# Prefix keys, values and states computed inside the S5 recurrence, with four output groups of a step ahead of the prefix tiles

**Trace summary.** How to read it: one execution, slowest core, us unless ns; L and a number is a source line. 1 busy time by engine, 2 the same in 40 slices (tenths; PEclk the granted TensorE clock), 3 DMA queues, 4 the chain that set the end, 5 groups by cost and what they waited for, 6 DMA issues and landing times.

```text
span 2115.8 us, 32511 instructions; the slowest of 8 cores (2104.5 to 2115.8 us)
## 1 busy us (share of the span) xinstructions
PE 1844.4 (87%) x12048; PEld 1011.2 (48%) x12048; DVE 847.3 (40%) x1558; ACT 461.0 (22%) x1086; POOL 274.0 (13%) x267
## 2 busy tenths in 40 slices
PE   1789333497999998979999999999999999999997
PEld 1456222243444444434554554555455455545653
DVE  6488588732535353522515113211411221131127
ACT  3454521131424342411310000000000000000114
POOL 3002000000313131211010120121021012101100
PEclk9999566699999999989999999999999999999999
DMA  9752004635657477457174983598099539728604
GB/s 216 162 164 89 12 2 80 91 93 116 103 111 104 105 109 151 95 163 93 20 107 54 139 121 39 87 120 113 1 127 117 76 52 147 101 20 119 61 14 166
DMA packets 307641, 204.24 MB, mean 97 GB/s; under 512 B 219296, under 2 KB 278560, under 8 KB 303776
## 3 DMA queue, kind: packets, MB, share of 16 engines
q0 software_dynamic: 258688, 104.87, 42.6%
q1 hardware_dynamic: 48800, 97.31, 14.9%
HBM read 279.19 MB, written 27.82 MB: 145 GB/s over the span
## 4 chain that ended last, share of the span: by engine, by line
PE 55%; ACT 0%; issue 0%; DVE 0%; DVEq 0%; ACTq 0%
PE ps L1375 32%; PE ps L1399 16%; PE ps L1352 6%; PE ps L244 0%; PE ps L1388 0%; DVE actT L1440 0%; ACT sil L1490 0%; ACT sqs L1497 0%; DVEq L1297 0%; ACT mixT L276 0%; ACT small L1504 0%; DVE small L1463 0%; DVE small L1466 0%; DVEq L1439 0%; ACTq L1489 0%
## 5 line engine op out<-in xcount | busy, mean ns | idle before, releaser
L1375 PE MATMUL ps<-mixT,wgu 128*128 128x384 bf16 x4224 | 689.0, 326 | 1.5 <-ACT mixT L276 1.3
L1375 PEld LDWEIGHTS ps<-mixT,wgu 128*128 128x128 bf16 x4224 | 413.1, 98 | 275.9 <-issue 1.8
L1399 PE MATMUL ps<-w,actT 128*128 128x512 bf16 x1584 | 342.8, 379 | 9.6 <-DVE actT L1440 9.6
L1440 DVE TENSOR_TENSOR actT<-sil,ps 128x384 bf16<-128x384 f32 x132 | 73.2, 555 | 598.1 <-ACT sil L1490 598.1
L1409 DVE TENSOR_TENSOR xn<-xn,ps 128x512 f32<-128x512 f32 x252 | 171.9, 687 | 260.7 <-PE ps L1399 177.3
L1490 ACT ACTIVATE sil<-ps 128x384 f32<-128x384 f32 x132 | 64.8, 491 | 908.2 <-PE ps L1375 908.2
L1399 PEld LDWEIGHTS ps<-w,actT 128*128 128x128 bf16 x1584 | 154.5, 98 | 197.3 <-issue 11.8
L1326 POOL DMA_DIRECT2D wgu<-w_f x88 | 101.0, 1153 | 596.7 <-PE ps L1375 533.2
L1026 PE MATMUL ps<-wkv,hTp 128*128 128x512 bf16 x512 | 117.4, 384 | 24.3 <-DMA hTp<-hT_d 12.2
L360 PE MATMUL ps<-ring,wblk 128*128 128x384 bf16 (+1 forms) x768 | 124.7, 323 | 15.6 <-DMA wblk<-w_in 13.6
L1039 PE MATMUL ps<-wqg,hTo 128*128 128x512 bf16 x576 | 136.5, 382 | 0.0
(11 more groups left out here) (210 smaller groups left out, 1565.3 us busy)
## 6 DMA issues: line engine op xcount, KB each, us to landing
wgu<-w_f POOLq DMA_DIRECT2D x88, 512.0 KB, 8.5
w<-w_f POOLq DMA_DIRECT2D x11, 2048.0 KB, 17.3
xa<-xs SPq DMA_DIRECT2D x17, 1024.0 KB, 8.2
hTp<-hT_d SPq DMA_DIRECT2D x32, 512.0 KB, 4.9
xn<-xs SPq DMA_DIRECT2D x9, 1024.0 KB, 9.0
y<-yo SPq DMA_DIRECT2D x18, 512.0 KB, 2.7
hT_d<-ring SPq DMA_DIRECT2D x17, 512.0 KB, 7.6
wqg<-w_in POOLq DMA_DIRECT2D x8, 1024.0 KB, 11.8
```

The lines of the kernel that those rows point to most:

```text
L1375: ins = pe.matmul(ps[pb + x][:, 0:cn], wgu[fc % 3][:, k, x, :], h2T[:, k, c0:c0 + cn], start=(k == 0), stop=(k == 15))
L1399: ins = pe.matmul(ps[4 + cb][:], actT[k][:, ri * 128:(ri + 1) * 128], w2[:, k, cb * 512:(cb + 1) * 512], start=(k == 0), stop=(k == G - 1))
L1440: v.tensor_tensor(out=actT[fi][:, c0:c0 + cn], in0=sil[n % 2][:], in1=ps[(n % 2) * 2 + 1][:, 0:cn], op=ALU.mult).then_inc(s_act, 1)
```

**Timings so far.**

| | us |
|---|---|
| median of 3 runs | 2123.81 (2123.35 to 2128.29) |
| profiled execution, its own time | 2117.44 |
| its span, slowest core | 2115.8 |
| spans of the 8 cores | 2104.5 to 2115.8 |
| TensorE busy | 1844.4 (87%) |
| VectorE busy | 847.3 (40%) |
| ScalarE busy | 461.0 (22%) |

**Computes.**

```python
h = rms_norm(x, norm_mix)
u, q, k, v, g = split(h @ w_in)                    # 2048 -> 5 x 1024
s5_out, s5_re, s5_im = s5_mixer(u, ...)            # diagonal complex recurrence over positions,
                                                   # y = Re(C x) + D*u, gelu, gate by sigmoid(y @ w_glu)
def step(r, (qc, kc, vc)):                         # retention, chunks of 128, per head
    scores = (qc @ kc.T) * mask
    o = scores @ vc + (qc @ r) * q_decay
    r_new = r * chunk_decay + (kc * k_decay).T @ vc
x = x + concat([s5_out, ret_out]) @ w_out          # ret_out = silu(g) * group_norm(o) * w
x = x + (silu(h2 @ gate) * (h2 @ up)) @ w_ffn_out  # h2 = rms_norm(x)
```

**Patch.** The k and v projections, the rotary and the state products of the 32 prefix tiles (4 pairs of heads of 8 tiles) move from the retention stage into the S5 recurrence. Step 0 holds tiles 0 to 9, step 1 tiles 10 to 19, step 2 tiles 20 to 28, step 3 tiles 29 to 31 (`XFROM`). In a step four output groups come first, then four prefix tiles, then the last two output groups, then the other prefix tiles. The state products gather in `ps[7]`, a pair's sum is kept as two bf16 parts (`Rhi`, `Rlo`), and the retention stage starts each pair by adding both back into `ps[7]` (`seed`). The output groups have one PSUM bank in place of two; `ps[5]` and `ps[6]` hold the projections. VectorE rotates prefix tiles at fixed places between the operations of steps 1 to 3. On ScalarE the angle tables (`E8s`, `E8c`) come ahead of the `Kop` evictions. Weights are loaded in halves of 1,024 rows, and the own tiles' `hTo` are loaded in the S5 gate. The retention stage runs 9 tiles a pair.

```diff
+        XPAIR = [1, 2, 3, 0]
+        XSLOT = [(4, 5, 6, 4)[i] if i < 4 else i % 2 if i < 16 else i % 4 for i in range(32)]
+        XFROM = [0, 10, 20, 29, 32]
 # SyncE
-                sp.wait_ge(s_y, 12)
-                for n in range(4):
-                    sp.dma_start(out=hTp[n][:], in_=hT_d[n]).then_inc(s_hTp[n], 16)
+                for n in range(32):
+                    if n in (1, 2):
+                        sp.wait_ge(s_si, 8)
+                    elif n == 3:
+                        sp.wait_ge(x_p, 1)
+                    elif n in (4, 5):
+                        sp.wait_ge(s_y, 6)
+                    elif n in (18, 19):
+                        sp.wait_ge(s_y, 12)
+                    elif n:
+                        sp.wait_ge(x_p, n - 1 if n < 18 else n - 3)
+                    sp.dma_start(out=hTx[XSLOT[n]][:], in_=hT_d[n % 8]).then_inc(s_hTx[XSLOT[n]], 16)
+                    if n >= 3:
+                        sp.wait_ge(xd_k, n - 2)
+                    sp.dma_start(out=xtab[n % 3][:], in_=rotd[n % 8]).then_inc(s_xtab[n % 3], 16)
 # GpSimd
+                g.wait_ge(s_si, 4)
+                load_half(g, xw[0], s_kvw[1], XPAIR[0], 0, 0)
...
+                g.wait_ge(x_p, 3)
+                load_half(g, xw[1], s_kvw[0], XPAIR[1], 0, 0)
+                g.wait_ge(s_y, 6)
+                load_half(g, xw[1], s_kvw[0], XPAIR[1], 0, 1)
+                g.wait_ge(x_p, 8)
+                load_half(g, xw[2], s_kvw[1], XPAIR[2], 0, 0)
                 g.wait_ge(s_y, 12)
+                load_half(g, xw[2], s_kvw[1], XPAIR[2], 0, 1)
+                g.wait_ge(x_p, 16)
+                for half in range(2):
+                    load_half(g, xw[3], s_kvw[0], XPAIR[3], 0, half)
 # TensorE
+                def pre_tile(n):
+                    pi, t = divmod(n, 8)
+                    if t == 0:
+                        pe.wait_ge(s_kvw[(pi + 1) % 2], 64 * (pi // 2 + 1))
+                    if n >= 2:
+                        pe.wait_ge(xa_k, n - 1)
+                        pe.wait_ge(xa_v, n - 1)
+                    pe.wait_ge(s_hTx[XSLOT[n]], 16 * XUSE[n])
+                    for k in range(16):
+                        ins = pe.matmul(ps[5 + n % 2][:], hTx[XSLOT[n]][:, k, :], xw[pi][k // 8][:, k % 8, :],
+                                        start=(k == 0), stop=(k == 15))
+                    ins.then_inc(x_p, 1)
+                    if n:
+                        pre_state(n - 1)
...
                 for cp in range(4):
-                    if cp < 3:
-                        state_in(cp + 1, 0)
-                        state_in(cp + 1, 1)
-                    out(cp)
+                    n = XFROM[cp]
+                    more = cp < 2
+                    if more:
+                        state_in(cp + 2, 0, 0)
+                    for g in range(4):
+                        out(cp, g)
+                    for i in range(n, min(n + 4, XFROM[cp + 1])):
+                        pre_tile(i)
+                    if more:
+                        state_in(cp + 2, 0, 1)
+                    out(cp, 4)
+                    if more:
+                        state_in(cp + 2, 1, 0)
+                    out(cp, 5)
+                    for i in range(n + 4, XFROM[cp + 1]):
+                        pre_tile(i)
+                    if more:
+                        state_in(cp + 2, 1, 1)
+                pre_state(31)
 # VectorE
+                def pre_rotate(upto):
+                    while kd.n < upto:
+                        n = kd.n
...
+                        v.wait_ge(xa_k, n + 1)
+                        v.wait_ge(s_xtab[n % 3], 16 * (n // 3 + 1))
+                        if n >= 2:
+                            v.wait_ge(x_s, n - 1)
...
+                        kd.on(v.tensor_tensor(out=xkh[n % 2][:], in0=xrA[:], in1=xrB[:], op=ALU.add))
 # retention, TensorE
+                def seed(hp):
+                    if hp:
+                        pe.wait_ge(a_R, 9 * hp)
+                    pe.matmul(ps[7][:, 0:256], ident[:], Rhi[:, (hp - 1) % 4, :], start=True, stop=False, skip_group_check=True)
+                    pe.matmul(ps[7][:, 0:256], ident[:], Rlo[:, (hp - 1) % 4, :], start=False, stop=False,
+                              skip_group_check=True).then_inc(p_kv, 1)
...
-                    ahead = lead(n)
-                    if ahead:
-                        kv_proj(ahead[0])
+                    if real(p) and p % NR == 0:
+                        seed(p // NR)
+                    if n + 1 < NTIL:
+                        kv_proj(n + 1)
```

More of the change, by code:

```diff
@@ L171, in build @@
         diag = sb("diag", [128, 8, 2, 128], BF16)
+        cnt_t = sb("cnt_t", [128, TC])
+        xkd = sb("xkd", [128, 8, 8])
+        xkh = [sb("xkh%d" % i, [128, 256], BF16) for i in range(2)]
+        xvh = [sb("xvh%d" % i, [128, 256], BF16) for i in range(2)]
+        xtab = [sb("xtab%d" % i, [128, 3, 64]) for i in range(3)]
+        Rhi = at(base + 124928, "Rhi", [128, 4, 256], BF16)
+        Rlo = at(base + 133120, "Rlo", [128, 4, 256], BF16)
+        xkx = [at(gnw_base + 1024 * i, "xkx%d" % i, [128, 256]) for i in range(2)]
+        xrA, xrB = [at(gnw_base + 2048 + 1024 * i, "xr%d" % i, [128, 256]) for i in range(2)]
         rt = at(gam_base, "rt", [128, 2, 2, 8, TC])
@@ L184, in build @@
+        XSLOT = [(4, 5, 6, 4)[i] if i < 4 else i % 2 if i < 16 else i % 4 for i in range(32)]
+        XUSE = [XSLOT[:i + 1].count(XSLOT[i]) for i in range(32)]
         s_kvw = [sem("wkv%d_in" % i) for i in range(2)]
         s_qgw = [sem("wqg%d_in" % i) for i in range(2)]
[L186 to L193, removed]
@@ L195, in build, with load_half @@
-        s_id, s_lam, s_gam, s_misc, s_bc, s_s5i = [sem(x + "_in") for x in ("id", "lam", "gam", "misc", "bc", "s5i")]
+        s_hTx = [sem("hTx%d_in" % i) for i in range(7)]
+        s_xtab = [sem("xtab%d_in" % i) for i in range(3)]
+        x_p, x_s, xa_k, xa_v, xa_R, xd_k, xd_c, xd_R = [sem("pre_" + x) for x in (
+            "kv_proj", "state", "k_ev", "v_ev", "R_hi", "k_rot", "k_chain", "R_lo")]
+        def load_half(g, w, done, hp, part, half):
+            for x in range(2):
+                c0 = ((2048, 3072), (1024, 4096))[part][x] + hp * 256
+                g.dma_start(out=w[half][:, :, x * 256:(x + 1) * 256],
+                            in_=w_in[half * 1024:half * 1024 + 1024, c0:c0 + 256].rearrange("(k p) c -> p k c", p=128)
+                            ).then_inc(done, 16)
@@ L196, in build @@
+        s_id, s_lam, s_gam, s_misc, s_bc = [sem(x + "_in") for x in ("id", "lam", "gam", "misc", "bc")]
         s_xa = [sem("xa%d_in" % i) for i in range(2)]
@@ L381, in _, with state_in @@
                             ins.then_inc(s_wt, 1)
-                def state_in(cp, part):
+                def state_in(cp, part, x):
                     c0, cn = (0, 128) if part == 0 else (128, 144)
[L385 to L404, removed]
@@ new lines, in state_in @@
+                    for r in range(2):
+                        for i in range(8):
+                            for q in range(4):
+                                Q = slice(q * 32, q * 32 + 32)
+                                ins = pe.matmul(ps[q][:, r * 256:r * 256 + cn], Wop[Q, ct, 7 - i, r, :],
+                                                uT[Q, ct, i, c0:c0 + cn], start=(i == 0), stop=(i == 7),
+                                                tile_position=(q * 32, 0), skip_group_check=True)
@@ L409, in out @@
+                    ins.then_inc(s_si, 1)
+                def out(cp, g):
+                    x, b = divmod(g, 3)
+                    ct, n, (t0, t1), yp = cp * 2 + x, cp * 6 + g, TS[b], ps[4]
+                    if g == 0:
+                        pe.wait_ge(s_xb, cp + 1)
+                    if n == 0:
                         pe.wait_ge(s_kev, 8)
                         pe.wait_ge(s_diag, 16)
-                    for x in range(2):
[L412 to L433, removed]
@@ L435, in _ @@
-                state_in(0, 0)
+                    else:
+                        pe.wait_ge(s_gl, n)
+                    for h in range(2):
+                        pe.matmul(yp[:, 0:(t1 - t0) * 144], diag[:, ct, h, :], uT[:, ct, t0:t1, 128:272],
+                                  start=(h == 0), stop=False, skip_group_check=True)
+                    for lag in range(t1):
+                        lo = max(lag, t0)
+                        pe.matmul(yp[:, (lo - t0) * 144:(t1 - t0) * 144], Kop[:, ct, lag, :],
+                                  uT[:, ct, lo - lag:t1 - lag, 128:272], start=False, stop=False,
+                                  skip_group_check=True)
@@ new lines, in out @@
+                    for i in range(t0, t1):
+                        for r in range(2):
+                            for q in range(4):
+                                ins = pe.matmul(yp[q * 32:q * 32 + 32, (i - t0) * 144:(i - t0 + 1) * 144],
```

(116 more changed lines are left out.)

469 lines of the change are left out of this document (258 added, 211 removed).

**Predicted.** It took VectorE to set the pace in the S5 recurrence and TensorE to limit the retention stage. Retention loses 150 us, seeding returns 2, the recurrence stage grows by 61: -87 us, 2037 us, range 2010 to 2070.

**Outcome.** Faster: a run takes 2.3% less time than it did.

The changed kernel takes 2073.41 us (2072.09 to 2079.08, 4 runs) against 2124.93 us (2123.35 to 2128.29, 4 runs): ratio 0.9768, 95% interval 0.9754 to 0.9782. It is faster by 51.5 us by the medians and by 49 us by the ratio, where 87 us were forecast; the forecast range began at 2010 and ended at 2070. In some executions the cores of one die have a lower granted clock and the kernel takes some per cent longer; no time given in this document is from one of those.

A forecast was written before the change was run, and what follows sets the result against it.

The forecast's parts named there:

- What leaves the retention stage: Retention stage: 117.4 us of prefix projections, 24.3 us idle before them and half of 16.9 us of state products, 150 us together.
- TensorE's work in the recurrence: S5 recurrence: ten prefix tiles of 3.7 us, output groups of 13.2 us and state products come to 56 us a step.
- The idle time to be filled: S5 recurrence: TensorE stands idle for 93.0 + 24.1 us, gaps in which the moved prefix work can hide.
- the length of the steps, 65, 63 and 54 us: First three steps of the S5 recurrence: estimated at these lengths instead of 41.2 us each, adding 58 us.
- late load of tile 4: S5 recurrence: tile 4 is loaded only after its step's output groups; loads take 4.9 us against 3.7 us of work.
- a collision of weight loads: S5 recurrence: weight loads colliding with tile loads would make the kernel slower by 10 to 30 us.
- The rotations on VectorE: S5 recurrence: three rotary operations of 0.42 us a tile, 13 to 15 us for ten tiles, bring VectorE to about 56 us.
- tail: End of the S5 recurrence: behind the last write of Xb, three tiles and the last rotation add 13 us.
- 3 x 41.2 = 123.6 us: S5 recurrence before the change: three steps of 41.2 us, the period between last writes of Xb, about 124 us.
- not 10: Start of the recurrence: building the angle tables ahead of the Kop evictions saves about 10 us.
- between 61 and 103: S5 stage: longer steps, the work behind the last Xb and the earlier start together make it grow by 61 us.
- VectorE did not set the pace any more: S5 recurrence: the forecast had VectorE setting the pace before the change, with the last write of Xb every 41.2 us.

**Why the prediction was wrong.**

The main cause of what was measured: the retention stage, where TensorE is the limit, lost 148.8 us with the prefix tiles (460.4 to 311.6 us). The S5 recurrence, which had only 74 us of idle TensorE (130.8 us long, 56.9 busy), grew by 111.6 us to take them (130.8 to 242.4 us) and started 8.2 us earlier, so the stage behind it starts 103.4 us later. The net is 2124.9 to 2073.4 us. With all prefix work left out the kernel takes 1967 us, about 1971 on the same scale: where it now stands, the prefix work costs some 105 us.

- **What leaves the retention stage was sized right.** Forecast 150 us less 2 for seeding the state; measured 148.8 from the first own projection to the first output projection. Leaving the prefix work out of the recurrence as well left that stage at 311.3 us, so no part of this gain came from there.
- **TensorE's work in the recurrence was sized right in sum.** The forecast put 56 us of products into a step of ten tiles. By the same terms, 32 tiles of 3.7, four times 13.2 of output groups and twice 5.8 of state inputs, the whole is 182 us; measured busy time is 182.3. That the two agree so closely is in part luck: the forecast took the 23.0 us row of the state inputs for the state products and left out the state products of the prefix tiles (9.0 us measured).
- **The idle time to be filled was read too high.** The forecast told of 93.0 + 24.1 us in which TensorE stands idle. These rows count from 240 us on; from the first output group to the gate it was 74 us. The sum does not use this number.
- **The step that failed is the length of the steps, 65, 63 and 54 us.** They were 84.6, 74.9 and 57.3. By its own terms the forecast allowed some 24 us in the three steps for the engines' waiting for each other; TensorE stood idle for 60.1 us of 242.4, with 0.88 of full clock on average. The prediction named the late load of tile 4, and a collision of weight loads as a risk of 10 to 30 us outside its sum, but it never added up the waits.
- **Late data was 15 us of it.** In the trace TensorE waits 10.3 us for tile inputs (5.8 of them for tile 4, which may be loaded only when step 0's six output groups are done) and 12.0 us for pair 2's weights. With those loads left out and other data used, the kernel was faster by 15 us (ratio to before 0.9698 against 0.9768), less than the 22.3 us of waits, as waits for rotated keys rose from 11.6 to 20.4 us.
- **The rotations on VectorE were 24 us of it.** The forecast had their time (13 to 15 us a step) and, but for 7 to 9 us a step, took the two engines as running side by side. But VectorE makes them at fixed places between the recurrence's operations: TensorE's next projection bank and its state product wait for them, and VectorE in turn stood for 83.1 us until keys were ready. Without them the kernel was faster by 24 us (0.9656), though the trace lists only 14.7 us of waits for rotated keys and for the rest of a pair's sum; the recurrence also had 6.4 us less of waits for data and 6.1 us less busy time, at a clock of 0.90 instead of 0.88. Loading only three rotary tables, so that no tile load stood behind a rotation, changed nothing (0.976).
- **The two add.** With both out the kernel took 2035 us (0.9579) with steps of 67.5, 58.5 and 45.1 us, and the gate started at 486.2 us; the forecast had steps of 65, 63 and 54 and the gate at 487. That the gates agree is in part luck: this recurrence is 196.6 us long, where the forecast's steps and tail make 208, and the forecast had two smaller slips. What is shown is that late data and rotations cost 40 us together, more than the 34 us by which steps and tail came out longer than forecast, so the 24 us allowed for waiting were too few; it is not shown that a kernel that does all the work could be without them.
- **The smaller slips:** the forecast compared its three steps with 3 x 41.2 = 123.6 us. From the first output group to the last step's first the kernel before takes 117.6 us, because step 3 makes no state inputs: 6 us more growth. The start moved 8.2 us, not 10. With the 34 us of longer steps and tail (242.4 against 208) that makes the 42 us between 61 and 103.
- **VectorE did not set the pace any more.** Xb for steps 1, 2 and 3 was ready at 347.3, 419.0 and 494.2 us, and TensorE reached it at 371.9, 446.8 and 504.1. Each step ended when TensorE was through with its own list of groups, tiles and state inputs, with the waits that lie in that list. Asking for the data earlier, with all six output groups in front of the tiles, took the wait for weights away and still made the kernel about 10 us slower (ratio 0.982): other waits in the list grew by 17 us, those for evicted state inputs (0.3 to 6.9) and for gelu (12.0 to 16.7) most, and the same products were busy some 10 us longer at a lower clock, 0.85. With the order of the list kept, less waiting for data did help, by the 15 us above.
- **The direction held, the range did not:** 2010 to 2070 left too little room upwards for a stage in which four engines and the loads take turns.

Not settled: how much of the 24 us is VectorE's own time and how much the order in which it makes the rotations, since no run kept the rotations and moved them; and how much the outputs' single bank costs with the prefix tiles in place (12.0 us of listed waits), which was not tried, as all eight banks are in use.

**What to carry to other kernels.**

Work moved from a stage where its engine is the limit into one where that engine idles gains the first stage's time in full, and costs in the second its own time, less the idle time that it fills, plus every hand-off it adds. Sum the busy time for a lower bound, then count the hand-offs: each tile that goes TensorE, ScalarE, VectorE and back costs when the other engine makes it at a fixed place of a long list. Look for who ends a step: here VectorE's result was ready 10 to 28 us early and TensorE's own list was the limit. Then an earlier result of that producer gives nothing, and only what shortens the list does: fewer waits in it (leaving out the late loads gave 15 us, the rotations 24), but not one wait traded for others by a new order (all output groups first: 10 us slower).

**What the runs showed of the hardware.**

- Short gaps went with the lower level of TensorE's clock after a long idle stretch. With about 0.8 us of waiting between output groups the last six took 20.4 us at a granted clock of 0.54 in the kernel without prefix work; without gaps, in the kernel before, the same six took 12.1 us at 0.78, both after more than 20 us of idleness (20.5 and 24.1). The Trainium skill, "TensorE: Matmul & The Clock Gate", section "A second HAM failure mode: psum-queue depth-cycling", describes a kernel in which micro-idles between groups of matmuls made the clock fall back and rise again at a cost; these two traces agree that such gaps can cost clock, but here it stayed low rather than going up and down.
- The same gaps did not always hold the clock down. At the start of step 1 of the changed kernel two products of 128x432 took 0.90 us at 371.87 and, after a gap of 0.79 us, 0.53 us at 374.53: the upper level. Over the four groups from 371.9 to 381.0 us, with gaps of 0.67 to 0.79 us between them, the granted clock was 0.95.
- A gap can cost twice: a prefix tile of step 0 took 5.3 and 5.8 us after waits of 2.0 and 5.9 us for its input, against 3.6 us otherwise; but after another wait of 1.9 us it took 3.6, and so not every gap does this.
- The cores did not wait alike for the same weights. In one execution of the changed kernel the wait for pair 2's weights was 12.0 us on core 2 and 4.0 us on core 5 (3.9 to 12.0 on the eight), and the gate started at 529.7 and 516.4 us. The gate's start differs by 15.9 us between the cores (513.8 to 529.7), where it differed by 6.2 us before (420.1 to 426.3). The metric takes the slowest.
